# Placing split weights at stated byte distances from the moving rows, and rotating attention queries before their norm is known

## The edit

It has two parts. First, the layout: the split weights get 32 spare elements and a gap behind each buffer, so that they can be written at 0 (`W_LOW`) or 128 bytes (`W_HIGH`) modulo 512 by the kind of piece, and every moving tile of a split product is put at 320 bytes (`MOVING`). The distance from weights to moving rows is then 192 bytes for products with 256 columns and 320 for those with 512; where the weights move, the distance from activations to weights is 192 for `val` and `vtok` (-320 modulo 512), and 320 for `tok` (-192), as it was for `tok` before. The small constants fill the gaps and arrive in six loads instead of one. Second, attention: the raw query times `q_norm_g_2` is rotated at once; its squares are summed per token by two one-column matmuls; and the reciprocal root of that sum multiplies the scores, one factor per row, where the fixed 128 ** -0.5 stood. The beats of a head fall from 10 to 8.

```diff
--- before.py
+++ after.py
@@ -24,20 +24,17 @@
 NEG = -1e30
 WAYS = 4
 
-SMALL = {}
-
-
-def _small(name, n):
-    SMALL[name] = (sum(w for _, w in SMALL.values()), n)
-
-
-for _n, _w in [("b_ada", 96), ("norm_mix_w", 16), ("norm_ffn_w", 16), ("conv_w", 120), ("conv_b", 24),
-               ("d_skip", 32), ("ssd_norm_w", 16), ("pool_scale", 16), ("final_norm_w", 16), ("c", 16),
-               ("c_ctx", 16), ("b_mod_2", 96), ("norm_mix_g_2", 16),
-               ("norm_ffn_g_2", 16), ("hg_lb_2", 32), ("hg_norm_g_2", 1), ("q_norm_g_2", 1),
-               ("k_norm_g_2", 1), ("attn_sink_2", 8), ("a_log", 1), ("dt_bias", 1)]:
-    _small(_n, _w)
-NSMALL = sum(w for _, w in SMALL.values())
+SMALL = [[("b_ada", 96)], [("b_mod_2", 96)],
+         [("norm_mix_w", 16), ("norm_ffn_w", 16), ("conv_b", 24), ("d_skip", 32)],
+         [("ssd_norm_w", 16), ("pool_scale", 16), ("final_norm_w", 16), ("c", 16), ("c_ctx", 16), ("hg_norm_g_2", 1),
+          ("q_norm_g_2", 1), ("k_norm_g_2", 1), ("attn_sink_2", 8), ("a_log", 1), ("dt_bias", 1)],
+         [("norm_mix_g_2", 16), ("norm_ffn_g_2", 16), ("hg_lb_2", 32)], [("conv_w", 120)]]
+PLACE = {n: (i, sum(w for _, w in group[:j]), w) for i, group in enumerate(SMALL) for j, (n, w) in enumerate(group)}
+NSMALL = [sum(w for _, w in group) for group in SMALL]
+BEGIN = [sum(NSMALL[:i]) for i in range(len(SMALL))]
+GAP = 96
+LINE = 128
+W_LOW, W_HIGH, MOVING = 0, 32, 80
 
 QT = KT // 4
 FIRST = ("dt", 0), ("conv", 16), ("conv", 17), ("conv", 18), ("conv", 19), ("conv", 0)
@@ -445,13 +442,13 @@
     busy, raw = {}, []
 
     def attend(h):
-        for n in range(10):
-            while n == 5 and len(keyed) < 2:
+        for n in range(8):
+            while n == 3 and len(keyed) < 2:
                 yield
             s.add("attend", h)
             if n == 1:
                 raw.remove(h)
-            if n < 9:
+            if n < 7:
                 yield
         busy[(h + 2) % WAYS] = False
 
@@ -625,7 +622,11 @@
 
 
 def program(nc, A, out, ctx):
+    top = [0]
+
     def sb(name, n, dt=F32, stack=ctx):
+        stack.callback(top.pop)
+        top.append(top[-1] + (n + 7) // 8 * 8)
         return stack.enter_context(nc.sbuf_tensor(name, [P, n], dt))
 
     M = Marks()
@@ -636,23 +637,32 @@
 
     raw_t = [sb(f"raw{i}", PIECE)[:, :] for i in range(NRAW)]
     raws = [Buf(t, f"raw{i}") for i, t in enumerate(raw_t)]
-    splits = [Buf((sb(f"whi{i}", PIECE, F32R)[:, :], sb(f"wlo{i}", PIECE, F32R)[:, :])) for i in range(NSPLIT)]
-    small = sb("small", NSMALL)
+    splits, gaps = [], []
+    for i in range(NSPLIT):
+        halves = []
+        for name in ("whi", "wlo"):
+            assert top[-1] % LINE == W_LOW
+            halves.append(sb(f"{name}{i}", PIECE + W_HIGH, F32R)[:, :])
+            gaps.append(sb(f"{name}{i}_gap", GAP)[:, :])
+        splits.append(Buf(tuple(halves)))
+    small = gaps[0:5] + [sb("conv_w", NSMALL[5])[:, :]]
+    near = gaps[5]
     cst = sb("cst", 5 * P)
     ident, ones, triF, triB, rotm = (cst[:, i * P:(i + 1) * P] for i in range(5))
     modv = sb("modv", 2 * 8 * 16)
     mv = modv[:, :].rearrange("p (l j k) -> p l j k", l=2, j=8)
+    misc = sb("misc", 64)
+    sb("hT_gap", (MOVING - top[-1]) % LINE)
     hT = [sb(f"hT{i}", 16 * 512, F32R)[:, :].rearrange("p (k n) -> p k n", k=16) for i in range(2)]
     res = sb("res", 16 * T)
     xR = res[:, :].rearrange("p (k n) -> p k n", k=16)
-    misc = sb("misc", 200)
-    e_eps = misc[:, 0:1]
-    av64 = misc[0:64, 1:2]
-    csil = misc[:, 16:48].rearrange("p (v k) -> p v k", v=2)
-    c2 = misc[:, 80:112].rearrange("p (k v) -> p k v", v=2)
-    avec = misc[:, 112:144].rearrange("p (v k) -> p v k", v=2)
-    sel = misc[:, 144:148].rearrange("p (v w) -> p v w", v=2)
-    lbv = misc[:, 168:200]
+    csil = near[:, 0:32].rearrange("p (v k) -> p v k", v=2)
+    c2 = near[:, 32:64].rearrange("p (k v) -> p k v", v=2)
+    e_eps, h_eps = near[:, 64:65], near[:, 70:71]
+    av64 = near[0:64, 65:66]
+    sel = near[:, 66:70].rearrange("p (v w) -> p v w", v=2)
+    avec = misc[:, 0:32].rearrange("p (v k) -> p v k", v=2)
+    lbv = misc[:, 32:64]
     lb, oml = lbv[:, 0:16], lbv[:, 16:32]
 
     scopes, names = [], [0]
@@ -671,6 +681,8 @@
         return carve(k * n, dt).rearrange("p (k n) -> p k n", k=k)
 
     def pair(k, n):
+        if top[-1] % LINE != MOVING:
+            carve((MOVING - top[-1]) % LINE)
         return [carve3(k, n, F32R) for _ in range(2)]
 
     def ring(n, make, after=None):
...
@@ -776,7 +788,7 @@
     scope()
     ropec, ropes = carve(T), carve(T)
     amask = carve3(2, 512)
-    rawq = ring(3, lambda: carve(T), f6)
+    rawq, sqq = ([Buf(cat[:, 3 * a + i, :], None, ("at_v", "cat", 3 * a + i)) for i in range(3)] for a in range(2))
     way_sc, way_pT = [], []
     way_qp, way_st = [], []
     for _ in range(WAYS):
@@ -810,11 +822,20 @@
     pieces, beats = plan.pieces, ahead(plan)
 
     def sm(name, i=0, n=None):
-        o, w = SMALL[name]
-        return small[:, o + i:o + i + (w - i if n is None else n)]
+        group, o, w = PLACE[name]
+        return small[group][:, o + i:o + i + (w - i if n is None else n)]
 
     def bc(ap, n=64):
         return ap.unsqueeze(2).to_broadcast([P, ap.shape[1], n])
+
+    def split(p):
+
+        name, idx = pieces[p][0:2]
+        low = {"w_first": True, "w_in2_i": True, "w_in2_v": True, "w_in_s": idx[0] < 20,
+               "w_in2_s": 8 <= idx[0] < 24 or idx[0] > 47}.get(name, False)
+        o = W_LOW if low else W_HIGH
+        hi, lo = S.buf("split", p)[0], S.buf("split", p)[1]
+        return hi[:, o:o + PIECE], lo[:, o:o + PIECE]
 
     def done(t):
 
@@ -835,7 +856,8 @@
     def sp(e):
         g = Seen(e)
         M.engine = "sp"
-        e.dma_start(small[:, :], A["small"]).then_inc(*up("small_in", n=16))
+        for i, n in enumerate(NSMALL):
+            e.dma_start(small[i][:, 0:n], A["small"][:, BEGIN[i]:BEGIN[i] + n]).then_inc(*up("small_in", n=16))
         e.dma_start(cst[:, :], A["consts"]).then_inc(*up("cst_in", n=16))
 
         def ada(c, k):
@@ -1020,7 +1042,7 @@
             if t.kind in ("tok", "val", "vtok"):
                 return by_tokens(t, p, a, b, g0, last)
             rhs = of_res(t.idx[0]) if t.kind == "res" else of[t.kind](t.idx)
-            whi, wlo = S.buf("split", p)[0], S.buf("split", p)[1]
+            whi, wlo = split(p)
             if g0 == 0 and (a == 0 or t.bank is not None):
                 if t.bank is None:
                     S.take(rings[t.ring], "ps", t)
...
@@ -1319,10 +1341,12 @@
         def attend(h):
             w, kv = (h + 2) % WAYS, h // 4
             yield
-            head_sum(("q", h), w, T)
-            yield
-            yield
-            rotate(("q", h), way_pT[w][:, 0, :])
+            S.take(rings["aux_c"], "rot", "q", h)
+            g.wait_ge(*S.freed("rot", "q", h), *at("at_a", "q", h))
+            ps = S.buf("rot", "q", h)
+            for i in range(2):
+                mm(ps[:, T + i:T + i + 1], S.buf("sqq", h)[:, i * P:(i + 1) * P], ones[:, 0:1])
+            mm(ps[:, 0:T], rotm, S.buf("rawq", h)).then_inc(*up("at_pe", "rot", "q", h))
             yield
             yield
             for i in range(2):
@@ -1409,7 +1433,7 @@
             S.take(splits, "split", p)
             S.free("split", p, by=("used", p))
             g.wait_ge(*at(S.sem("raw", p), "raw", p), *S.freed("split", p))
-            fn(S.buf("split", p)[0][:, 0:n], S.buf("raw", p)[:, 0:n], ACT.Copy).then_inc(*up("hi", p))
+            fn(split(p)[0][:, 0:n], S.buf("raw", p)[:, 0:n], ACT.Copy).then_inc(*up("hi", p))
 
         def silu(m):
             ns = 2 if m < 20 else 1
@@ -1710,14 +1734,17 @@
         def ev_aq(t):
             h = t.idx
             S.take(rawq, "rawq", h)
-            S.free("rawq", h, by=("at_v", "hn", "q", h))
-            g.wait_ge(*done(t), *S.freed("rawq", h))
-            fn(S.buf("rawq", h), S.buf("ps", t)[:, 0:T], ACT.Copy).then_inc(*up("at_a", "q", h))
+            S.free("rawq", h, by=("at_v", "rope", "q", h))
+            S.take(sqq, "sqq", h)
+            S.free("sqq", h, by=("at_pe", "rot", "q", h))
+            g.wait_ge(*done(t), *S.freed("rawq", h), *S.freed("sqq", h))
+            fn(S.buf("sqq", h), S.buf("ps", t)[:, 0:T], ACT.Square)
+            fn(S.buf("rawq", h), S.buf("ps", t)[:, 0:T], ACT.Copy, scale=sm("q_norm_g_2")).then_inc(*up("at_a", "q", h))
             S.free("ps", t, by=("at_a", "q", h))
 
         def head(key, w, src, came, n):
             S.claim(ways[w], "way", *key)
-            S.free("way", *key, by=("at_v", "rope", *key) if key[0] == "k" else ("at_v", "cat", 8 + key[1]))
+            S.free("way", *key, by=("at_v", "rope", *key))
             g.wait_ge(*came, *S.freed("way", *key))
             fn(way_sc[w][:, 0, 0:n], src, ACT.Square).then_inc(*up("at_a", "sq", *key))
             yield
@@ -1732,9 +1759,11 @@
 
         def attend(h):
             w = (h + 2) % WAYS
```

(42 more changed lines are left out.)

## What the kernel has to compute

```python
q = rms_norm(q.reshape(B, T, ATT_KV_HEADS, G, HEAD_DIM_2), q_g)
...
ql = axial_rope(ql, row, col)
...
s_band = jnp.einsum('bnqhgd,bnkhd->bhgnqk', qb, k_band).astype(jnp.float32) * scale
s_ctx = jnp.einsum('bnqhgd,bkhd->bhgnqk', qb, kc).astype(jnp.float32) * scale
...
probs = jax.nn.softmax(jnp.concatenate([s_band, s_ctx, sink_col], axis=-1), axis=-1)
```

## Baseline

| | |
|---|---|
| three runs, median (lowest to highest) | 3482.7 us (3473.25 to 3486.85) |
| the profiled execution, its time | 3471.63 us |
| its span | 3469.8 us |
| TensorE matmul busy | 3327.1 us (96%), 24680 matmuls |
| VectorE, ScalarE, GpSimd busy | 2399.8, 1558.5, 196.7 us |
| split products with hT moving, stationary whi and wlo | 11360 and 5680 matmuls, of them 1248 and 624 with 512 columns |
| split products with a pair (`t`) moving, stationary whi and wlo | 3136 and 1568 matmuls |
| attention, 2500 to 2730 us | TensorE busy 190.55 us, VectorE 178.09 us of 230 us |

### Profiler output for the unedited kernel

One profiled execution on the slowest core, in us unless ns is written; L12 is line 12 of the kernel. 1 busy time (PEld: TensorE's weight loads), 2 busy tenths in 40 slices (PEclk: granted clock), 3 DMA queues, 4 the chain that ended last, 5 costly groups with the idle time before them and its releaser, 6 DMA issues. The chain is left out here.

```text
span 3469.8 us, 58419 instructions
## 1 busy us (share of the span) xinstructions
PE 3327.1 (96%) x24680; PEld 3081.8 (89%) x24680; DVE 2399.8 (69%) x3432; ACT 1558.5 (45%) x2191; POOL 196.7 (6%) x364
## 2 busy tenths in 40 slices
PE   6989999899999999999999999999997899999999
PEld 3477788789999989999999988988886899999999
DVE  6776666547777776678888666776787677545554
ACT  2243545544444344443444555465454544434443
POOL 0000000001111000000001100101000000000000
PEclk9999999999999999999999999999999999999999
DMA  7632223448888768777777555655553588655565
GB/s 292 242 115 74 85 98 112 182 155 295 287 303 306 258 227 276 276 262 272 267 273 273 187 179 201 207 191 197 188 181 114 187 278 277 191 189 194 194 189 175
DMA packets 201717, 732.94 MB, mean 211 GB/s; under 512 B 22384, under 2 KB 22640, under 8 KB 200944
## 3 DMA queue, kind: packets, MB, share of 16 engines
q1 hardware_dynamic: 150912, 540.70, 45.3%
q0 software_dynamic: 49824, 183.52, 16.0%
q10 hardware_dynamic: 720, 4.98, 0.4%
HBM read 727.01 MB, written 2.10 MB: 210 GB/s over the span
## 5 line engine op out<-in xcount | busy, mean ns | idle before, releaser
L924 PE MATMUL ps<-hT,whi 128*128 128x256 f32 (+1 forms) x11360 | 2159.7, 292 | 0.0
L924 PEld LDWEIGHTS ps<-hT,whi 128*128 128x128 f32 x11360 | 1781.2, 189 | 60.5 <-issue 6.5
L924 PE MATMUL ps<-hT,wlo 128*128 128x256 f32 (+1 forms) x5680 | 1696.4, 299 | 58.2 <-DVE wlo L1839 23.9
L1839 DVE TENSOR_TENSOR wlo<-raw,whi 128x1024 fp32r<-128x1024 f32 (+1 forms) x978 | 1176.2, 1207 | 737.8 <-ACT whi L1412 734.9
L1412 ACT ACTIVATE whi<-raw 128x1024 fp32r<-128x1024 f32 (+1 forms) x978 | 1014.8, 1042 | 857.1 <-PE ps L924 849.2
L924 PEld LDWEIGHTS ps<-hT,wlo 128*128 128x128 f32 x5680 | 1077.3, 190 | 119.0 <-issue 77.8
L924 PE MATMUL ps<-t,whi 128*128 128x256 f32 x3136 | 560.2, 282 | 0.0
L924 PEld LDWEIGHTS ps<-t,whi 128*128 128x128 f32 x3136 | 482.9, 189 | 0.2
L924 PE MATMUL ps<-t,wlo 128*128 128x256 f32 x1568 | 443.4, 283 | 6.6 <-DVE wlo L1839 6.5
L924 PEld LDWEIGHTS ps<-t,wlo 128*128 128x128 f32 x1568 | 296.6, 189 | 7.7 <-DVE wlo L1839 7.4
L1854 DVE CUSTOM_DVE_ANT_0 t<-t,small 128x1024 f32<-128x1024 f32 x192 | 243.1, 1279 | 9.1 <-DMA t<-in_w_mod 8.9
(11 more groups left out here) (225 smaller groups left out, 1607.7 us busy)
## 6 DMA issues: line engine op xcount, KB each, us to landing
raw<-in_w_in_s SPq DMA_DIRECT2D x250, 512.0 KB, 4.8
t<-in_w_mod POOLq DMA_DIRECT2D x192, 512.0 KB, 4.8
raw<-in_w_ffn_gu SPq DMA_DIRECT2D x176, 512.0 KB, 5.2
raw<-in_w_gu SPq DMA_DIRECT2D x176, 512.0 KB, 4.6
t<-in_w_ada_r POOLq DMA_DIRECT2D x128, 512.0 KB, 5.4
t<-in_w_ada_s SPq DMA_DIRECT2D x64, 512.0 KB, 4.6
raw<-in_w_out SPq DMA_DIRECT2D x64, 512.0 KB, 4.7
raw<-in_w_ffn_down SPq DMA_DIRECT2D x64, 512.0 KB, 4.6
```

Of the source, the lines that this page charges most:

```text
L924: return e.matmul(o, l, r, start=start, stop=stop)
L1839: tt(lo[:, 0:n], S.buf("raw", p)[:, 0:n], hi[:, 0:n].bitcast(F32), ALU.subtract).then_inc(*up("lo", p))
```

## On the chip

The edit saved 0.8% of the run time.

The changed kernel takes 3447.1 us (median of five runs, 3433.6 to 3457.1); the kernel before takes 3473.3 us (median of five runs, 3469.1 to 3486.9; the three of the time before are among them). The ratio is 0.992, with a 95% interval of 0.9898 to 0.9943: 20 to 35 us less. A second series gave 3449.8 us for ten runs of the change and a ratio of 0.9938 (0.9906 to 0.9969). The profiled execution has a span of 3444.4 us, 25.4 less than before.

A forecast was written before the change was run, and what follows sets the result against it. TensorE was taken to bound nearly all of the kernel (busy 3327 of 3470 us), so matmul pitch counts. 16 + 9 + 12 - 1 = 36 us took 3482.7 to 3447 us, range 3412 to 3480.

The forecast's parts named there:

- Attention, forecast as 12 us of recovered idle time: Attention stretch, TensorE idle 39 of 230 us: dropping eight reciprocals, eight norm multiplications and two waits per head recovers 12 us.
- The small matmuls that replaced the sum over ones: Attention: two one-column matmuls replace the sum over ones (256 columns), about even.
- The pairs, forecast as 16 of at most 23 us: Pairs (hid, dT, fT), 4704 matmuls, 480 to 192 bytes: 118.0 to 113.2 ns gives 23 us, counted as 16.
- hT, forecast as unmoved unless the new layout slows it: 256-column hT at 192 bytes already shows 113.2 and 117.6 ns; the sum has no term for it.
- the forecast's slower case: Pitch follows something else: gates and last feed-forward stage at 117.6 ns cost 29 us, other gains fail, 3505 us; slower 0.09.
- The 512 columns, forecast as 9 us: hT's 1872 matmuls with 512 columns go to 320 bytes: about 5 ns each, 9 us.
- The six loads, forecast as 1 us: Kernel start: six small loads instead of one may cost 1 us.

## Review

### Why the time fell as forecast, and why the forecast gain was 10 us too large

The main cause of the gain is in two parts. Attention got shorter by 11.3 us: 248.4 us before, 237.1 after, 236.9 to 237.2 in every trace with the new attention and 246.9 with the old one in the new layout. And the pairs left the pitch of 118.3 ns: in the trace of the change the four long down projections took 18.4 us less together, and with the pairs alone put back at 480 bytes the changed kernel took 3461.0 us, 11 to 14 us more than the change in its two series (3447.1 and 3449.8). What else moved in that trace nearly cancels: 9.2 us less in the out product with the first half of the first feed-forward part, 10.3 us more in the gates, 3.9 us more in values, scan and keys, 0.6 us less up to the gates.

Attention's part is shown: it came in every trace with the new attention, in four layouts, and went with the old one. The pairs' faster pitch is shown in the traces, but what it leaves in the time is not sharp: the second series of the change spreads over 44 us, and with the attention of before in the new layout the kernel took 3466.2 us, a ratio to the kernel before of 0.9984 with an interval of 0.9955 to 1.0013.

**Attention, forecast as 12 us of recovered idle time: near, 9.9 us of idle time and 11.3 us in all.** The forecast took it from eight reciprocals of 1.75 us and two waits of each head, in a stretch where VectorE was nearly as busy as TensorE. VectorE lost 16 us and TensorE's idle time fell from 41.4 to 31.5 us; its waits for VectorE's part of the weights fell from 9.4 to 2.0 us and those for ScalarE's transposed probabilities from 8.3 to 4.2 us. Which of the reciprocals, the multiplications and the shorter chain gave how much was not separated. The small matmuls that replaced the sum over ones were about even, as forecast (TensorE busy 207.0 and 205.6 us).

**The pairs, forecast as 16 of at most 23 us: right mechanism, size near.** At 480 bytes every long down projection in the traces of two kernels ran at 118.3 ns; at 192 bytes they ran at 113.3 or at 117.8. In the first trace of the change the four down projections lost 18.4 us together, in the second 13.7; the medians keep 11 to 14.

**hT, forecast as unmoved unless the new layout slows it: the missed step.** The forecast saw that hT at 192 bytes shows both pitches, and its sum has no term for hT, as if each stretch kept the pitch it had. They do not. With the change run twice, the first feed-forward part's first stretch took 246.7 us in one execution and 255.8 in the other, and with only the attention's code put back the last feed-forward part took 739.8 instead of 711.9 us. In the first trace of the change the gates ran slower by 10.3 us, which is the forecast's slower case in small (that case is mis-added in the forecast: 29 us on 3482.7 are 3512, not 3505), and the stretch behind them faster by 9.2. A pitch, once taken, often holds over hundreds of matmuls, and in the long stretches it is carried from hT into the pairs and back when both stand at 192 bytes. With the pairs at 480 bytes, hT begins behind the long down projections and in the long stretches of the gates at 113.3 ns, in both traces; the gates took 489.3 and 489.9 us there, and 488.8 to 500.2 us in five traces with the pairs at 192. So bringing the pairs to 192 also takes away what set hT right after each of them. This fits the spread of the times: 23 and 24 us with the pairs at 480 (the kernel before in 25 runs, the change with the pairs put back in 10; 19 us in 19 further runs of the kernel before), 44 to 46 us with the pairs at 192 bytes, in three kernels of 10 runs each (23 us in the first five runs of the change), and 33 us with hT and pairs at 320. It also fits that the pairs moved alone left the median at 3473.8 us (3474.3 before). That this handing on is what eats part of the pairs' gain is argued from the traces, not isolated.

A change of pitch can be watched. In the timeline of the change, TensorE alone (start, us, instruction), the steps between starts are 0.34 us for three matmuls up to 1644.49; there one matmul at the border of two weight pieces lasts 0.33 instead of 0.28 us, the next comes late, and from there on three take 0.35 to 0.36 us until the down projection begins at 1876 us:

```profile
1643.81 0.28 PE L946 MATMUL ps<-hT,wlo 128*128 128x256 f32 x1
...
1644.15 0.28 PE L946 MATMUL ps<-hT,wlo 128*128 128x256 f32 x1
...
1644.49 0.33 PE L946 MATMUL ps<-hT,wlo 128*128 128x256 f32 x1
...
1644.89 0.28 PE L946 MATMUL ps<-hT,wlo 128*128 128x256 f32 x1
...
1645.25 0.28 PE L946 MATMUL ps<-hT,wlo 128*128 128x256 f32 x1
```

The place is not chance. In the trace of the kernel before, the same matmul of that half, the 145th, does the same:

```profile
1648.98 0.28 PE L924 MATMUL ps<-hT,wlo 128*128 128x256 f32 x1
...
1649.32 0.33 PE L924 MATMUL ps<-hT,wlo 128*128 128x256 f32 x1
...
1649.73 0.28 PE L924 MATMUL ps<-hT,wlo 128*128 128x256 f32 x1
```

So it does with the pairs put back at 480 bytes and with the attention of before in the new layout (at 1641.98 and 1639.03 us): all four traces that reach this matmul at 113.3 ns leave it at 117.8, and the four others run this half at 117.8 ns from its start. The place is therefore set by the program, with or without the new layout, and what differs between the traces is the pitch at which it is reached. What picks the pitch stays open; nothing was run to settle it.

**The 512 columns, forecast as 9 us: mis-sized.** The forecast read 5 ns from four starts rounded to 10 ns. Over successive matmuls of hT the mean pitch went from 233.2 to 229.9 ns, so 3.3 ns x 1872 = 6 us is the estimate from the traces, and it returned to 233.2 when these products were put back at 192 bytes (the products by tokens of the second block went to 320 with them). In the stretch of the convolutions it gave 1.7 us (375.0 to 373.4), and the scan's part of the kernel came out 3.9 us longer in the trace.

**The six loads, forecast as 1 us:** the first dense product starts 2.0 us later (57.1 and 59.1 us).

**The landing.** The forecast time of 3447 us met the median, but the forecast drop of 36 us did not: it is 26 us, with an interval of 20 to 35. The 3482.7 us it started from was a median of three runs; 25 later runs of the same kernel have a median of 3473.1. That the time was met is luck: a base 9 us too high and a gain 10 us too large cancelled.

The Trainium skill, "TensorE: Matmul & The Clock Gate", section "Back-to-back issue gap", gives 262 cycles for 256 columns and 518 for 512 as the isolated gap of a matmul at the full clock. At 2.4 GHz that is an estimated 109 and 216 ns by the page's figures; the traces show 113.3 to 118.3 and 230 to 233 ns, so every pitch here lies 4 to 8% above it. The Trainium skill, "SBUF — State Buffer", section "Who interferes with whom", calls TensorE's port for the moving operand and that for weight loads independent. By that alone a distance between the two tiles would not matter; the traces show 118.3 ns at 480 bytes against 113.3 or 117.8 at 192, and the measurement decides.

### What to carry to other kernels

Where TensorE runs back to back, read the pitch stage by stage, as the length of a busy stretch over its matmuls: differences of 4% that no wait shows become visible, and an address change can be priced by it. But take the pitch from at least two executions of the same program before pricing anything with it; here a stage moved by 9 us at equal code and addresses, which is a third of the whole gain. And a base of three runs can be 9 us off where executions spread by 18 to 23 us; the forecast of a difference should be judged against a difference.

### What the runs showed of the hardware

- Products with 256 moving columns in the 32-bit matmul format ran at one of three pitches at the full granted clock: 113.3 or 117.8 ns with the moving rows 192 or 320 bytes from the weights modulo 512, 118.3 ns at 480 bytes.
- Which of the first two it is can differ between executions of the same program: 246.7 and 255.8 us for one stretch in two traces. A pitch held for up to 740 us, a whole feed-forward part.
- The fall from 113.3 to 117.8 ns came at the same matmul of the second half of the first feed-forward part, the 145th, in all four traces that reached it at 113.3 ns.
- With 512 columns the mean pitch of hT was 229.9 ns at 320 bytes and 233.2 at 192.
- A reciprocal of 128 x 256 took VectorE 1747 ns; one of 128 x 2 took 157 ns.
